# A chunked RWKV-7 mix in a decoder block: the next chunk's operands are written before y and the state

**Trace summary.** How to read it: one execution, slowest core, us unless ns; L and a number is a source line. 1 busy time by engine, 2 the same in 40 slices (tenths; PEclk the granted TensorE clock), 3 DMA queues, 4 the chain that set the end, 5 groups by cost and what they waited for, 6 DMA issues and landing times.

```text
span 1787.2 us, 36529 instructions
## 1 busy us (share of the span) xinstructions
PE 1655.4 (93%) x15177; PEld 1007.8 (56%) x15177; DVE 1083.7 (61%) x2485; ACT 475.3 (27%) x1111; POOL 372.3 (21%) x471
## 2 busy tenths in 40 slices
PE   5999999999999899999999999977999999999990
PEld 3455444544444666767667645545777775555550
DVE  2486526555666366565665535555778877776754
ACT  5221323333443232333232311112222122212110
POOL 3030000000222556446464250110000000000003
PEclk9999999999999999999999999988999999999995
DMA  9376229001212412232212286389899999999997
GB/s 349 119 271 244 70 77 303 24 24 32 98 59 101 156 44 63 58 125 57 66 42 57 105 305 226 142 273 373 330 425 427 428 427 427 427 428 426 429 399 292
DMA packets 137661, 390.00 MB, mean 218 GB/s; under 512 B 13882, under 2 KB 83432, under 8 KB 124300
## 3 DMA queue, kind: packets, MB, share of 16 engines
q1 hardware_dynamic: 113744, 304.72, 44.9%
q10 hardware_dynamic: 15708, 54.73, 8.4%
q0 software_dynamic: 8112, 29.23, 4.4%
HBM read 335.29 MB, written 66.08 MB: 225 GB/s over the span
## 4 chain that ended last, share of the span: by engine, by line
PE 68%; DMA 15%; DVE 10%; SPq 3%; issue 2%; POOL 1%; ACT 1%; ACTq 0%; POOLq 0%; DVEq 0%
PE bank L326 66%; DMA arena<-in_w_e_out 11%; SPq L450 2%; DMA arena<-in_w_ada 1%; DVE arena L2184 1%; POOL arena L887 1%; DMA arena<-y_slots,ints 1%; DMA arena<-in_w_in 1%; PE bank L1073 1%; DVE arena L2395 1%; DVE arena L2609 0%; DVE arena L2359 0%; DVE arena L2402 0%; DVE arena L2353 0%; DVE arena L2063 0%
## 5 line engine op out<-in xcount | busy, mean ns | idle before, releaser
L326 PE MATMUL bank<-arena 128*32 128x256 f32 (+11 forms) x14798 | 1610.1, 382 | 50.6 <-DMA arena<-in_w_e_in 8.6
L326 PEld LDWEIGHTS bank<-arena 128*32 128x32 f32 (+4 forms) x14798 | 963.0, 133 | 673.3 <-issue 449.1
L2599 DVE STREAM_TRANSPOSE arena<-arena 32x256 f32<-32x256 f32 x372 | 161.8, 435 | 5.7
L2609 DVE STREAM_TRANSPOSE arena<-arena 32x128 f32<-32x128 f32 x384 | 157.9, 411 | 4.8
L887 POOL DMA_INDIRECT arena<-y_slots,ints x16 | 17.0, 1063 | 546.7 <-DMA y_slots<-arena 541.7
L1901 ACT ACTIVATE arena<-bank 128x128 f32<-128x128 f32 x96 | 19.7, 278 | 398.4 <-PE bank L326 398.4
L2590 DVE TENSOR_TENSOR arena<-bank,arena 128x512 f32<-128x512 f32 x64 | 35.5, 558 | 99.6 <-PE bank L326 99.6
L1893 ACT ACTIVATE arena<-arena 128x96 f32<-128x96 f32 x248 | 92.1, 460 | 5.2 <-DVE arena L2599 5.2
L807 POOL TENSOR_TENSOR arena<-arena 64x256 f32<-64x256 f32 x96 | 70.1, 730 | 66.2 <-DVE arena L2329 59.5
L2353 DVE TENSOR_TENSOR arena<-arena,bank 128x128 f32<-128x128 f32 (+1 forms) x40 | 11.4, 284 | 83.1 <-PE bank L326 83.1
L2063 DVE RECIPROCAL arena<-arena 128x512 f32<-128x512 f32 x10 | 33.5, 3348 | 30.4 <-ACT arena L1608 30.4
(11 more groups left out here) (352 smaller groups left out, 1324.4 us busy)
## 6 DMA issues: line engine op xcount, KB each, us to landing
arena<-in_w_e_in SPq DMA_DIRECT2D x64, 2048.0 KB, 24.2
arena<-in_w_e_out SPq DMA_DIRECT2D x32, 2048.0 KB, 25.2
arena<-in_w_ada SPq DMA_DIRECT2D x12, 2048.0 KB, 12.5
arena<-in_w_in SPq DMA_DIRECT2D x48, 512.0 KB, 4.3
arena<-x_slots ACTq DMA_DIRECT2D x32, 512.0 KB, 10.2
y_slots<-arena ACTq DMA_DIRECT2D x32, 288.0 KB, 9.0
y_slots<-arena POOLq DMA_DIRECT2D x21, 384.0 KB, 17.2
arena<-in_w_in SPq DMA_DIRECT2D x3, 2048.0 KB, 21.1
```

Source lines behind the costliest of these rows:

```text
L326: return nc.tensor.matmul(o, l, r, start=start, stop=stop)
L2599: ins = V.transpose(e_xT[s][ts(b, QT), :, ts(t, QT)], rows[:, :, b, :])
L2609: ins = V.transpose(hT[ts(q, QT), :, ts(t, QT)], e_h[ts(c, QT), r, :].rearrange("p (n k) -> p k n", k=4))
```

**Timings so far.**

| what | value |
|---|---|
| median of 3 runs | 1786.66 us (1784.25 to 1786.69) |
| the profiled execution's own time | 1788.97 us |
| its span, first to last instruction | 1787.2 us |
| PE busy | 1655.4 us (93%) |
| DVE busy | 1083.7 us (61%) |
| ACT busy | 475.3 us (27%) |
| POOL busy | 372.3 us (21%) |
| the chunks of the time mix, begin of the transposes of chunk 2 to those of chunk 3 | 689.83 to 744.36 us |
| mean granted TensorE clock | 0.973 of full speed |

**Reference program.**

```
def step(S, inp):
    r_t, w_t, k_t, v_t, av_t, bv_t = inp
    sa = einsum('bhij,bhj->bhi', S, av_t)
    S = S * w_t[:, :, None, :] + sa[..., None] * bv_t[:, :, None, :] + v_t[..., None] * k_t[:, :, None, :]
    return S, einsum('bhij,bhj->bhi', S, r_t)
...
mu = mean(y); var = mean(square(y - mu))
y = ((y - mu) * rsqrt(var + A_LN_EPS)) * lnx_g + lnx_b
bonus = sum(rh * kh * r_k, axis=-1, keepdims=True) * vh
y = (y + bonus) * g
```

**Change tried.** The order of DVE's work at the end of a chunk is turned round, and PE's wait for it is split.

- `operands(c + 1)` moves ahead of the wait for `a_Y`, and so ahead of the state and of `y`.
- After `a_Y`, `y` is collected first and signals `y_read` (a new semaphore, in the place of the former `b_num`); the four state instructions follow and signal `a_state` as before.
- PE's `scores(c + 1)` now waits for `y_read` ahead of the transposes and for `a_state` ahead of the products. Before, one wait (`a_abkr`, the operands) covered all of it, since DVE wrote the operands last.
- `bonus_keys(c)` moves from the end of chunk c-1 into step 3 of the inverse of chunk c (chunk 0's stays where it was).
- `y_turned(c - 1)` moves on PE behind the four gate products that it stood ahead of in step 6.
- `y_centred` waits for `y_read` in place of a wait on its own engine's last step.

```
             def scores(c):
                 pe.wait_ge(sem("a_abkr"), c + 1)
                 pe.wait_ge(sem("mix_staged"), 2 * NT + c + 1)
+                if c:
+                    pe.wait_ge(sem("y_read"), at("y_read") + c)
                 for p in range(2):
                     E.transpose(PS[0][:, ts(p, P)], a_ar[:, p, 0, :], ident)
...
                 ins.then_inc(sem("a_tr"), 1)
+                if c:
+                    pe.wait_ge(sem("a_state"), c)
                 for p in range(2):
...
                     ins.then_inc(sem("a_A1"), 1)
+                    side(c, 6 + 4 * q, 8 + 4 * q)
                     if q == 6 and c:
                         y_turned(c - 1)
-                    side(c, 6 + 4 * q, 8 + 4 * q)
...
-            def y_centred():
+            def y_centred(c):
+                dve.wait_ge(sem("y_read"), at("y_read") + c + 1)
...
                         gated_half(2 * c - 1, q - 2, (mp, m_t)[q - 2], 4 + q)
+                    if q == 3 and c:
+                        bonus_keys(c)
                     if q == 1 and c:
-                        y_centred()
+                        y_centred(c - 1)
...
                 TT(a_bv, a_tok[:, 2, :].rearrange("p (h n) -> p h n", h=H), bc(a_bon, N), ALU.mult)
                 if c < NT - 1:
-                    bonus_keys(c + 1)
+                    operands(c + 1)
                 dve.wait_ge(sem("a_Y"), c + 1)
+                for a in range(2):
+                    ins = V.tensor_copy(a_y.rearrange("p (q a) n -> p q a n", a=2)[:, :, a, :],
+                                        PS[3 + a][:, 0:128].rearrange("p (q n) -> p q n", q=2))
+                lk(ins)
+                TT(a_y, a_y, PS[1][:, 0:256].rearrange("p (h n) -> p h n", h=H), ALU.add).then_inc(sem("y_read"), 1)
                 for h in range(H):
...
                 ins.then_inc(sem("a_state"), 1)
-                for a in range(2):
-                    ins = V.tensor_copy(a_y.rearrange("p (q a) n -> p q a n", a=2)[:, :, a, :],
-                                        PS[3 + a][:, 0:128].rearrange("p (q n) -> p q n", q=2))
-                lk(ins)
-                lk(TT(a_y, a_y, PS[1][:, 0:256].rearrange("p (h n) -> p h n", h=H), ALU.add))
-                if c < NT - 1:
-                    operands(c + 1)
                 gated(2 * c)
```

More of the change, by code:

```diff
@@ L36, in hybrid_block @@
                  "tb2_in": ("x_ss", 2), "tb3_in": ("vecs_T", 2), "s_made": ("b_conv", 4), "g_out": ("b_silu", 4),
-                 "c_made": ("c_normed", 5), "g_sum": ("c_nm", NT), "wa_in": ("ada_sum", 12)}
+                 "c_made": ("c_normed", 5), "g_sum": ("c_nm", NT), "wa_in": ("ada_sum", 12), "y_read": ("b_num", NT)}
         def at(name):
@@ L2413, in _ @@
                 tmix(c, c == 0)
-            y_centred()
+            y_centred(NT - 1)
             y_variance()
```

**Outcome.** Run time went down by 0.52%.

| | before | changed kernel |
|---|---|---|
| median | 1786.66 us (1784.25 to 1787.36, 6 runs) | 1777.22 us (1775.15 to 1779.11, 6 runs) |
| the profiled execution, its span | 1788.97, 1787.2 us | 1775.15, 1773.0 us |
| chunk 2, from its transposes to the next ones | 54.53 us | 53.21 us |
| seven chunk intervals, chunk 0 to chunk 7 | 384.29 us | 375.72 us |
| mean granted TensorE clock | 0.973 | 0.975 |

The ratio is 0.9948, 95% interval 0.9935 to 0.9961: 9.4 us faster, by the interval 7.0 to 11.6. The seven chunk intervals alone give 8.57 us of it: six give 1.32 each, and the first, which has no transposes of y in it, gives 0.64 (57.13 to 56.49 us). The rest cannot be told from scatter: from the last chunk's transposes to the end, the profiled executions of the kernels of this study differ among themselves by up to 6.8 us (817.9 to 824.7).

The account below looks back on a forecast made before the run. TensorE held 68% of the chain, with waits for VectorE to remove. Chunk ends 6.1 plus y's transposes 2.6 gave 8.7 us off the profiled 1788.97, so 1780.3 and a median of 1778.0 us; range 1775.0 to 1785.0.

Parts of the forecast that it names:

- The chunk end, 0.87 us each: TensorE's transposes of the operands start unheld at seven chunk ends: 0.87 us each, 6.1 us in all.
- The operands in POOL's busy stretch: VectorE's four operands, moved earlier: two held by POOL at 1.2 to 1.5 us each, two near 0.4.
- The row that the prediction gave for it: State instruction L2402, which reads a bank, starts and runs at its usual pace; cited for the GpSimd lockout rule.
- The spare time: At the chunk end, y ready 0.7 us before the transposes, the state 0.55 us before its products.
- y's transposes, 0.37 us: Step 6 on TensorE: behind four gate products, y's transposes no longer wait; 0.37 us times 7, 2.6 us.
- The bonus keys at nothing: Step 3 of the inverse: the two moved keys cost nothing, or 0.1 us a chunk if both are held.
- one sign that was named: In the changed kernel's profile, VectorE would still be idle for TensorE ahead of step 4's sum.
- The 1.3 us that the prediction reckoned: Delay of step 4's sum that stays hidden, as TensorE wants it only for step 5: 1.3 us.
- A wait in the place of the one removed: Rival at the chunk end: the state comes late for its products, 0.4 us each, 2.8 us stay; chance 0.12.
- All four operands held: Rival at the chunk end: POOL holds every operand, products 0.77 us later, 1789.5 us; chance 0.05.
- The keys' cover gone: Rival in step 3 of the inverse: 9.8 us lost against 8.7 won, 1787.8 us; chance 0.05.
- Hidden behind the chunks: Rival in the expert stage: its transfers set an end that does not move, 1786.7 us; chance 0.06.

Follow-up runs that it names:

- e2: Changed kernel with y's transposes back ahead of the four gate products of step 6: 1780.44 us, ratio 0.9965 to the kernel before.
- e3: Kernel before with only the bonus keys moved into step 3 of the inverse, the old order otherwise kept: 1781.35 us, ratio 0.9968.
- e4: Changed kernel with the bonus keys back at the chunk end, ahead of the four operands: 1777.57 us, ratio 0.9947 to the kernel before.
- e7: Changed kernel with `middles`, four tiny VectorE instructions, moved from step 2 to step 4 of the inverse: 1776.19 us, ratio 0.9947 to the kernel before.
- e5: Changed kernel with the four state instructions back ahead of y's copies and sum: 1780.1 us, ratio 0.9962 to the kernel before.
- e6: Changed kernel with the four operands written twice at each chunk end but the first: 1781.28 us, ratio 0.9974 to the kernel before.
- e1: Kernel before with only y's transposes moved behind the four gate products of step 6: 1784.35 us, ratio 0.9986.
- e10: Changed kernel with the two bonus keys of step 3 written twice: 1777.12 us, ratio 0.9951 to the kernel before.

**Why the prediction was right.**

Forecast 1778.0 us, measured 1777.22; the sum was 8.7 us, and the seven chunk intervals shrank by 8.57. The parts were right one by one, as below; that the two totals lie so close is in part luck. The seven intervals hold seven chunk ends but only six transposes of y (the seventh comes behind the last chunk's own transposes), and the first interval gave 0.64 us in place of 0.93; chunk 0 takes between 55.00 and 57.31 us in the kernels of this study.

- **The chunk end, 0.87 us each.** e2 measures 0.93; of the difference, 0.05 us is that the way from the first transpose to the state's products takes 1.02 us where the transposes were held (744.36 to 745.38) and 0.97 where they are not (688.26 to 689.23). Taking the price from where unheld transposes begin, and not from the listed idle time of 0.71, was right; e3 shows the listing at its worst, with a loss of 0.31 us and nothing listed.
- **The operands in POOL's busy stretch.** Expected two held to 1.2 to 1.5 us and two near 0.4, 3.67 us in all; measured 1.48, 1.48, 0.41, 0.41, and 686.40 - 682.84 = 3.56. The rule weighed there (the Trainium skill, "SBUF — State Buffer", section "Who interferes with whom") has a VectorE instruction with two inputs in SBUF shut out for the length of a GpSimd one that reads SBUF, and this trace agrees: the two that met such an instruction were held, and in e4 all four are free once POOL's last has ended at 741.30. For the other half of that rule, one input in SBUF, the same section of the Trainium skill makes a condition that the prediction left out: "outside the 2-port perf modes". The row that the prediction gave for it shows nothing, since L2402 starts at 740.69, when POOL's last had ended at 740.62. What the runs show is that L2306, which reads a bank, takes 0.68 us at 711.30 beside POOL's L773 and 0.69 at 715.42 with POOL silent, but that L2181, with one input in the arena, is held (e7); whether it runs in such a mode no row shows.
- **The spare time.** Expected 0.7 us for y and 0.55 for the state; measured 1.00 and 0.88: the operands end 0.11 us earlier than reckoned, and y's copies and sum take 0.86 us behind them (686.40 to 687.26) in place of 0.97. e5 and e6 show that it is spent where it was put: either edit of VectorE's stream at this place comes out as a wait at y's transposes.
- **y's transposes, 0.37 us.** e1 measures 0.40 per chunk with everything else as before.
- **The bonus keys at nothing.** Right in the sum, wrong in one sign that was named: VectorE is no longer idle ahead of step 4's sum. The two keys take 1.37 us, one held by POOL's L794 beside them as estimated, and just fill the gap; the sum is not later against the gate. e10 shows 0.64 us of cover beyond that. The 1.3 us that the prediction reckoned were not tried to their end.
- **What the prediction did not see.** The keys' move was not needed. Removing them from the chunk end wins 0.62 of the 0.93 us when done alone (e3), but behind the new order their return costs nothing (e4), since they then meet POOL in the operands' stead.
- **The rivals.** A wait in the place of the one removed: no wait at either half of the split one. All four operands held: two were. The keys' cover gone: e10. Hidden behind the chunks: the medians fall by about seven times the gain of a chunk (e1 2.6 us for 7 x 0.40, e2 6.5 for 7 x 0.93), SP's requests still wait for TensorE (278.3 us in 56 waits, against the earlier trace rows), and the time from the last chunk's transposes to the end did not grow (824.7 us before, 818.7 after).

**What to carry to other kernels.**

At the end of a stage, put the work that does not need the late result ahead of the wait for it, and give each consumer a wait of its own, in the order in which the other engine wants the results. The order was tried (e5); the split of the wait was not tried by itself. In the changed kernel the state ends 0.09 us behind the begin of the transposes, so one wait for both would hold them by 0.23 us, an estimate with the 0.14 us of e5. Price a wait by where the engine would have started unheld, not by the idle time listed. Before moving an instruction out of a crowded place, ask what inherits its collisions: here POOL held whatever stood there, and it did not matter whether the keys or the operands.

**What the runs showed of the hardware.**

- What a VectorE instruction costs beside POOL had little to do with its size: the four of 128x2 elements took 2.03 us from start to end in step 2 (single ones 0.69 and 1.17) and 0.50 us in step 4 with POOL silent (0.16 to 0.17 each). An operand of 128x256 took 1.48 us beside POOL and 0.41 alone.
- When TensorE waits for VectorE, the time from the end of the releasing instruction to TensorE's start comes on top, and it is not always the same. At the operands' transposes it was 0.14 us in e5 and 0.15 in e6, where y's sum released them, but 0.06 in the kernel before (744.30 to 744.36) and 0.05 in e3, where the last operand did. What makes the difference was not tried.
